# A turned factor made by an identity product in the block inversion of a delta-rule scan

## The chip, the cores and the metric

One program runs on 1 core of one Trainium2 chip. Its engines are TensorE (PE; PEld is its weight load), VectorE (DVE), ScalarE (ACT), GpSimd (POOL) and SyncE (SP), with 16 DMA engines. The metric is the device time of one execution in microseconds, median of the runs.

## The reference, cut to what matters

The program computes two transformer blocks. The change lies in one of three token mixers of the second, a recurrence over time for each head (64 keys, 64 values, 4 heads, two directions):

```
def _rwkv7_scan(r, w, k, v, kk, a):
    def step(S, inp):
        r_t, w_t, k_t, v_t, kk_t, a_t = inp
        sa = -jnp.einsum('nhvk,nhk->nhv', S, kk_t)
        S = S * w_t[:, :, None, :] + sa[..., None] * (kk_t * a_t)[:, :, None, :] + v_t[..., None] * k_t[:, :, None, :]
        return S, jnp.einsum('nhvk,nhk->nhv', S, r_t)
```

The kernel computes it by chunks of 64 tokens. Inside a chunk every token's update depends on those before it, through a triangular 64x64 matrix; its inverse is the "factor" of this case.

## The kernel before, in words

Everything is fp32. `rwkv()` holds the scan. There are 10 tiles of 128 tokens and two directions, so 20 items; an item is a tile in one direction: two chunks of 64 tokens (one in partitions 0 to 63, one in 64 to 127) by 4 heads, eight 64x64 problems. Items use three sets of buffers (`lane`) in turn, each with two PSUM banks given out in turn to the uses named in `Slots`; `sl.free` makes TensorE wait until the use before last of the same bank was read out.

For each item TensorE does, in this order: the gates (`lo`, L2358 and L2359), running sums (`cum`, L2366 and L2368), transposes (`tr`, L2378), Gram products (`gram`, L2390), then the inversion, and then `wt` (L2431) and `ub` (L2439), the products of the factor with keys and values. The inversion starts from 2x2 blocks and doubles the block at each of five levels s = 2, 4, 8, 16, 32. With T the factor of the blocks so far (`TT_`) and A the masked matrix (`am`, made on GpSimd at L2555), a level computes X = A T (`x`, L2402), copies it to SBUF on ScalarE (L2534), multiplies T and X (`tt`, L2412), and subtracts the product on VectorE (L2499). A matmul takes its left factor turned, so the kernel carries T twice, as T and as its transpose (`TT_`, `TN`, side by side in `TTN`), and updates both: `tt` does two sets of eight products at each level but the last.

A 64x64 product uses a quarter of the array: its row half is set by the partitions of its operands, its column half by the partitions of its output. In `x`, `tt`, `x1`, `ub` row half and column half are the same and both halves write one bank. In `gram` and `wt` all four pairings of row half and column half are used, with a bank for each row half.

A second program (`chain`) carries the state over the chunks of an item: `u` (L2608), `dz` (L2618) and, for the 16 items whose outputs are wanted, `end` (L2625 and L2630), with additions on VectorE (L2656, L2662, L2664, L2645, L2673).

The order on each engine comes from `staged`. Each item's program is a generator cut into ticks; in every tick each live item issues one piece, the oldest first. A new item enters every PERIOD = 7 ticks, its chain LONG = 18 ticks after it. All engines keep this order. So in the steady part seven ticks repeat, one period for one item, and TensorE's pieces are (n is the oldest item in the inversion, n+1 and n+2 the next):

- tick a: `wt`, `ub` of n; `tt` of level 1 of n+1
- tick b: `x` of level 2 of n+1; `tr` of n+2
- tick c: `tt` of level 2 of n+1; `gram` 0 of n+2; `u` of the chain
- tick d: `x` of level 3 of n+1; `gram` 1 of n+2; `dz`
- tick e: `tt` of level 3 of n+1; `x` of level 0 of n+2; `u`; `lo` of n+3
- tick f: `x` of level 4 of n+1; `tt` of level 0 and `x1` of n+2; `dz`
- tick g: `tt` of level 4 of n+1; `x` of level 1 of n+2; `end`; `cum` of n+3

Between the scan and what follows, and before it, stands a `gate()`: all engines wait for all others. No bulk load runs beside the scan.

Of the kernel before, what the change touches and what calls it, by code (L numbers as in the profile page):

```python
# [9 lines left out]
ALU = mybir.AluOpType  # L10
# [3 lines left out]
P = 128  # L14
# [264 lines left out]
def program(nc, A, B, out, ar, ps, sems, known, pe, dve, act, pool, sp):  # L279
# [1344 lines left out]
    class Slots:  # L1624
# [630 lines left out]
    def rwkv():  # L2255
# [56 lines left out]
        class lane:  # L2312

            def __init__(self, i):
                self.la2, self.kd, self.bb, self.acs, self.ep, self.em, self.ex = (al(n) for n in (512, 256, 256, 256, 256, 256, 256))
                self.sg, self.aa = self.la2[:, 0:256], self.la2[:, 256:512]
                self.al_, self.be, self.ka, self.rh = (al(256) for _ in range(4))
                self.tr = al(1024)
                self.aT, self.bT, self.kT, self.rT = (self.tr[:, 256 * j:256 * j + 256].rearrange("p (g t) -> p g t", g=2) for j in range(4))  # L2320
                self.AB, self.BQ = al(512), al(768)
                self.AN = self.AB[:, 256:512]
                self.BT, self.QK_, self.QB = (self.BQ[:, 256 * j:256 * j + 256] for j in range(3))
                self.TTN, self.XX = al(512), al(256)
                self.TT_, self.TN = self.TTN[:, 0:256], self.TTN[:, 256:512]
                self.am = [al(256), al(256)]
                self.WT, self.X1, self.UB, self.q1 = (al(256) for _ in range(4))
                self.WTv = z3(self.WT)
                self.gs, self.sc = al(8), al(4)
                self.gsv = self.gs.rearrange("p (g c) -> p g c", g=2)  # L2330
                self.sl = Slots([bank(2 * i), bank(2 * i + 1)])
                for n in range(i, len(items), 3):
                    give = self.sl.give
                    give("lo", n), give("cum", n), give("tr", n, 0), give("tr", n, 1)
                    for q in range(2):
                        give("gram", n, q, 0), give("gram", n, q, 1)
                    for s_ in LEVELS:
                        give("x", n, s_), give("tt", n, s_)
                        if s_ == 2:
                            give("x1", n)  # L2340
                    give("wt", n, 0), give("wt", n, 1), give("ub", n)

        lanes = [lane(i) for i in range(3)]

# [3 lines left out]
        def pre_tensor(e, n):  # L2348
# [42 lines left out]
                op.then_inc(Tn.hit("gram", n, gi), 1)  # L2391
                yield
            for li, s_ in enumerate(LEVELS):
                o = sl.of("x", n, s_)
                sl.free(e, Vn, Sn, "x", n, s_)
                AM = b.am[li % 2]
# [7 lines left out]
                yield  # L2404
                o = sl.of("tt", n, s_)
                sl.free(e, Vn, Sn, "tt", n, s_)
                e.wait_ge(*Sn.at("free", "x", n, s_))
# [5 lines left out]
                op.then_inc(Tn.hit("tt", n, s_), 1)  # L2413
                if s_ == 2:
                    o = sl.of("x1", n)
                    sl.free(e, Vn, Sn, "x1", n)
                    there(e, n)
                    e.wait_ge(*Vn.at("free", "gram", n, 1, 1))
                    for h in range(4):
                        hs_ = slice(64 * h, 64 * h + 64)  # L2420
                        for tp in half:
                            op = e.matmul(o[tp, hs_], b.BT[tp, hs_], v[tp, hs_], start=True, stop=True)
                    op.then_inc(Tn.hit("x1", n), 1)
                yield
            e.wait_ge(*Vn.at("tt", n, 5))
            for c in range(2):
# [3 lines left out]
                    hs_ = slice(64 * h, 64 * h + 64)  # L2430
                    op = e.matmul(sl.of("wt", n, c)[half[h % 2], 64 * (h // 2):64 * (h // 2) + 64], b.al_[tp, hs_], b.TT_[tp, hs_], start=True, stop=True)  # L2431
            op.then_inc(Tn.hit("wt", n), 1)
            o = sl.of("ub", n)
            sl.free(e, Vn, Sn, "ub", n)
            e.wait_ge(*Sn.at("free", "x1", n))
            for h in range(4):
                hs_ = slice(64 * h, 64 * h + 64)
                for tp in half:
                    op = e.matmul(o[tp, hs_], b.TT_[tp, hs_], b.X1[tp, hs_], start=True, stop=True)  # L2439
            op.then_inc(Tn.hit("ub", n), 1)  # L2440
            yield

        def pre_vector(e, n):
# [34 lines left out]
            for gi, grp in enumerate(grams(b, want)):  # L2478
                w_ = len(grp)
                dst = (b.AB, b.BQ)[gi][:, 0:256 * w_].rearrange("p (q g two n) -> p two q g n", q=w_, g=2, two=2)  # L2480
                o_, nc_ = cat[("rm", "rpf" if f else "rpb")[gi]]
                o_ = CONST + o_ + (64 if gi == 0 and not f else 0)
                msk = ar[:, o_:o_ + 64 * w_].rearrange("p (q n) -> p q n", q=w_).unsqueeze(2).broadcast_to([P, w_, 2, 64])
                e.wait_ge(*Tn.at("gram", n, gi))
                for pa in range(2):
                    e.tensor_tensor(dst[:, pa], sl.of("gram", n, gi, pa)[:, 0:P * w_].rearrange("p (q g n) -> p q g n", q=w_, g=2), msk, ALU.mult).then_inc(Vn.hit("free", "gram", n, gi, pa), 1)
                if gi == 0:
                    o_ = CONST + cat["lv1"][0] + (0 if f else 64)
                    lv = ar[:, o_:o_ + 128].rearrange("p (q n) -> p q n", q=2).unsqueeze(2).broadcast_to([P, 2, 4, 64])
                    e.wait_ge(*Vn.own())  # L2490
                    e.tensor_tensor(b.TTN.rearrange("p (q h n) -> p q h n", q=2, h=4), b.AB.rearrange("p (q h n) -> p q h n", q=2, h=4), lv, ALU.mult).then_inc(Vn.hit(), 1)
                    e.wait_ge(*Vn.own())
                    e.tensor_tensor(h64(b.TTN), cm("id64").unsqueeze(1).broadcast_to([P, 8, 64]), h64(b.TTN), ALU.subtract).then_inc(Vn.hit("tt", n, 0), 1)
                yield
            for li, s_ in enumerate(LEVELS):
                yield
                w_ = 512 if s_ < 32 else 256
                e.wait_ge(*Tn.at("tt", n, s_))
                e.tensor_tensor(b.TTN[:, 0:w_], b.TTN[:, 0:w_], sl.of("tt", n, s_)[:, 0:w_], ALU.subtract).then_inc(Vn.hit("free", "tt", n, s_), 1)  # L2499
                Vn.note("tt", n, li + 1)  # L2500
                yield
            yield

        def pre_scalar(e, n):
# [26 lines left out]
            yield  # L2531
            for li, s_ in enumerate(LEVELS):
                e.wait_ge(*Tn.at("x", n, li))
                e.activation(b.XX, sl.of("x", n, s_)[:, 0:256], ACT.Copy).then_inc(Sn.hit("free", "x", n, s_), 1)  # L2534
                yield
                if s_ == 2:
                    e.wait_ge(*Tn.at("x1", n))
                    e.activation(b.X1, sl.of("x1", n)[:, 0:256], ACT.Copy).then_inc(Sn.hit("free", "x1", n), 1)
                yield
            e.wait_ge(*Tn.at("wt", n))  # L2540
            for c, tp in enumerate(half):
                e.activation(b.WTv[:, :, tp], sl.of("wt", n, c)[:, 0:P].rearrange("p (g t) -> p g t", g=2), ACT.Copy, scale=-1.0).then_inc(Sn.hit("free", "wt", n, c), 1)
            e.wait_ge(*Tn.at("ub", n))
            e.activation(b.UB, sl.of("ub", n)[:, 0:256], ACT.Copy, scale=-1.0).then_inc(Sn.hit("free", "ub", n), 1)
            yield

        def pre_gpsimd(e, n):
# [47 lines left out]
        def chain_tensor(e, n):  # L2595
# [4 lines left out]
            yield  # L2600
            for ci, c in enumerate(s.chunks):
                tp = half[c]
                e.wait_ge(*Sn.at("free", "wt", n, 1))
# [32 lines left out]
        def chain_vector(e, n):  # L2636
# [15 lines left out]
            for ci, c in enumerate(s.chunks):  # L2652
                tp = half[c]
                e.wait_ge(*Tn.at("u", n, ci))
                e.wait_ge(*Sn.at("free", "ub", n))
# [1208 lines left out]
```

## Time and profile before

| what | value |
|---|---|
| runs, median (lowest to highest) | 4727.53 us (4726.03 to 4728.73), 3 runs |
| profiled execution | 4730.53 us |
| its span in the trace | 4728.4 us |
| mean granted TensorE clock | 0.941 |
| PE busy | 4203.1 us (89%), 28006 instructions |
| DVE, ACT, POOL busy | 1978.1, 1349.0, 517.5 us |

The profiled execution's own time is its span and 2.13 us around it. One fp32 matmul shows as two MATMUL and two LDWEIGHTS instructions.
### The profile page before, as it was taken

The page shows a single profiled execution, that of the slowest core. Times are in us where ns is not written, and L with a number is a line of the kernel's source. Part 1 is how long each engine was busy: PE and PEld are TensorE (multiplying, and loading weights), DVE is VectorE, ACT ScalarE, POOL GpSimd, SP SyncE. Part 2 cuts the span into 40 slices and gives each one's busy share as a digit, 9 for nine tenths or more (in the row PEclk, how much of TensorE's full clock was granted, in tenths as well). Part 3 has the DMA queues.
Part 4 walks back from the last instruction along what each step waited for, and adds up shares of the span by engine and source line. Part 5 has one row for each costly group of instructions (what it writes and reads, how often), then busy time and mean ns, then how long its engine had stood idle before and what let it go on. Part 6 is the DMA issues. An engine that isn't in the chain of part 4 may idle for free. (4 is left out here: it accounts for less than half of the span.)

```text
span 4728.4 us, 68997 instructions
## 1 busy us (share of the span) xinstructions
PE 4203.1 (89%) x28006; PEld 2447.3 (52%) x28006; DVE 1978.1 (42%) x3941; ACT 1349.0 (29%) x3134; POOL 517.5 (11%) x535
## 2 busy tenths in 40 slices
PE   5999889999998999999997756888698799999994
PEld 2455466644444665355446645767585344443331
DVE  1455256512563664334205665666356222222224
ACT  2125355411244553122113443333132111111110
POOL 0000000000000000000000002222002423222220
PEclk9999999999999999999997877898898899999997
DMA  5122330131323203313011012000304678999995
GB/s 192 52 72 71 119 111 18 63 115 34 97 78 117 91 18 136 143 59 97 28 65 45 2 35 82 3 3 3 116 1 155 236 251 289 320 317 334 333 331 154
DMA packets 199188, 565.69 MB, mean 120 GB/s; under 512 B 24449, under 2 KB 115186, under 8 KB 185426
## 3 DMA queue, kind: packets, MB, share of 16 engines
q1 hardware_dynamic: 162450, 441.90, 25.9%
q0 software_dynamic: 36416, 119.29, 9.2%
q8 instruction: 228, 3.74, 0.3%
q14 instruction: 94, 0.77, 0.1%
HBM read 437.02 MB, written 124.11 MB: 119 GB/s over the span
## 5 line engine op out<-in xcount | busy, mean ns | idle before, releaser
L729 PE MATMUL banks<-arena 128*128 128x512 f32 (+1 forms) x2928 | 1124.5, 541 | 9.8 <-ACT arena L584 5.7
L729 PEld LDWEIGHTS banks<-arena 128*128 128x128 f32 x2928 | 556.3, 192 | 537.4 <-issue 498.0
L3269 PE MATMUL banks<-arena 128*32 128x512 f32 (+2 forms) x2896 | 561.0, 595 | 4.2 <-DMA arena<-in_experts 3.4
L1250 PE MATMUL banks<-arena 128*128 128x256 f32 (+1 forms) x1152 | 377.5, 482 | 18.7 <-DMA arena<-y_d 14.4
L3269 PEld LDWEIGHTS banks<-arena 128*32 128x32 f32 (+2 forms) x2896 | 198.4, 130 | 357.8 <-issue 354.1
L1469 PE MATMUL banks<-arena 96*128 96x512 f32 (+1 forms) x800 | 329.2, 546 | 32.4 <-DMA arena<-k_d 19.9
L1520 DVE TENSOR_REDUCE arena<-banks 128x1 f32<-128x512 f32 (+1 forms) x400 | 226.4, 592 | 293.3 <-PE banks L1469 293.3
L1250 PEld LDWEIGHTS banks<-arena 128*128 128x128 f32 x1152 | 222.2, 194 | 165.4 <-issue 145.7
L3288 PE MATMUL banks<-arena 128*32 128x512 f32 (+2 forms) x1448 | 286.4, 595 | 1.7 <-DVE arena L3318 1.2
L3353 ACT ACTIVATE arena<-banks 128x256 f32<-128x256 f32 x79 | 30.5, 385 | 781.3 <-PE banks L3269 781.3
L3236 POOL DMA_INDIRECT r_d<-arena x125 | 181.5, 1452 | 639.2 <-DVE arena L3318 536.1
L3325 DVE SCALAR_TENSOR_TENSOR arena<-arena,banks 128x256 f32<-128x256 f32 x79 | 38.1, 482 | 494.4 <-ACT arena L3353 494.4
L1573 ACT ACTIVATE arena<-banks,arena 128x512 f32<-128x512 f32 (+1 forms) x400 | 242.1, 616 | 2.2 <-DVE arena L1523 2.2
L1469 PEld LDWEIGHTS banks<-arena 96*128 96x128 f32 x800 | 143.1, 193 | 187.9 <-issue 163.0
L1565 ACT ACTIVATE arena<-banks 128x256 f32<-128x256 f32 (+1 forms) x272 | 132.1, 486 | 302.1 <-PE banks L1477 301.9
L753 ACT ACTIVATE arena<-banks 128x512 f32<-128x512 f32 (+1 forms) x121 | 65.6, 542 | 519.5 <-PE banks L729 519.5
L1262 DVE SCALAR_TENSOR_TENSOR arena<-banks,arena 128x256 f32<-128x256 f32 (+1 forms) x72 | 43.2, 599 | 370.2 <-PE banks L1250 370.2
L3318 DVE TENSOR_TENSOR arena<-banks,arena 128x1024 f32<-128x1024 f32 x79 | 96.8, 1226 | 225.5 <-PE banks L3288 225.5
L1492 PE MATMUL banks<-arena 128*64 128x128 f32 x2624 | 174.6, 277 | 12.1 <-ACT arena L1565 4.5
L1153 DVE SCALAR_TENSOR_TENSOR arena<-arena 128x1296 f32<-128x1296 f32 (+1 forms) x120 | 171.0, 1425 | 3.2
L1477 PE MATMUL banks<-arena 128*128 128x128 f32 x1312 | 169.7, 275 | 0.0
L560 ACT ACTIVATE arena<-arena 128x256 f32<-128x256 f32 (+1 forms) x136 | 62.7, 489 | 372.0 <-DVE arena L536 176.3
(500 smaller groups left out, 5659.5 us busy)
## 6 DMA issues: line engine op xcount, KB each, us to landing
arena<-in_experts SPq DMA_DIRECT2D x64, 3072.0 KB, 13.0
arena<-in_ada_w SPq DMA_DIRECT2D x12, 2048.0 KB, 7.8
arena<-in_w_in SPq DMA_DIRECT2D x23, 1024.0 KB, 5.5
arena<-in_w_mod SPq DMA_DIRECT2D x8, 2048.0 KB, 18.6
arena<-in_w_out SPq DMA_DIRECT2D x6, 2048.0 KB, 11.5
arena<-in_w_in SPq DMA_DIRECT2D x5, 2048.0 KB, 8.6
arena<-in_tokens SPq DMA_DIRECT2D x4, 2048.0 KB, 17.8
arena<-in_w_mod SPq DMA_DIRECT2D x8, 1024.0 KB, 5.0
```

The source lines that it names most:

```text
L729: i = e.matmul(self.out_of(n), lhs, rhs, start=k == 0, stop=k == KT - 1)
L1153: e.scalar_tensor_tensor(z[:, lo:hi], a[:, lo - 15 + j:hi - 15 + j], reg(cw + 2 * j + ft, 1), z[:, lo:hi], ALU.mult, ALU.add).then_inc(Vn. ...
L1250: i = e.matmul(bank(n % 4)[:, 0:nn], w[:, q, :], H[:, q, t0:t0 + nn], start=q == 0, stop=q == KT - 1)
L1469: op = e.matmul(bank(q)[:, 0:P * jn], QT[turn[ti] % 3][:, h, :], KTt[:, h, P * j0:P * (j0 + jn)], start=True, stop=True)
L1477: op = e.transpose(bank(3 + q)[:, P * j:P * j + P], pr[n % 2][:, P * (j0 + j):P * (j0 + j) + P], ident)
L1492: op = e.matmul(b[64 * (h % 2):64 * (h % 2) + 64, 0:P], V[:, j, 64 * h:64 * h + 64], ptr[n % 4][:, P * j:P * j + P], start=j == 0, stop=j ...
L1520: e.tensor_reduce(c[:, o:o + 1], bank(q)[:, 0:P * jn], AX.X, ALU.min).then_inc(Vn.hit("max", n), 1)
L1565: e.activation(ptr[n % 4][:, P * j0:P * (j0 + jn)], bank(3 + q)[:, 0:P * jn], ACT.Copy).then_inc(Sn.hit("turn", n, q), 1)
L1573: e.activation(pr[n % 2][:, P * j0:P * (j0 + jn)], bank(q)[:, 0:P * jn], ACT.Exp, bias=c[:, 3:4], scale=-1.0, accum_out=c[:, 4 + q:5 + q]) ...
L3236: e.indirect_dma_start(r_d[i % 2], bass.IndirectOffsetOnAxis(ap=lists[rows.start][0:rows.stop - rows.start, q, 0:1].bitcast(U32), axis=0), ...
L3269: op = e.matmul(ABK[(q - q0) % 2][rows, :], xT[(q - q0) % 2][:, P * k:P * k + P][:, rows], weights[:, i % SLOTS, 512 * k:512 * k + 512], s ...
L3288: op = e.matmul(OBK[rows, 512 * n:512 * n + 512], hT[(q - q0) % 2][:, P * f:P * f + P][:, rows], weights[:, i % SLOTS, o:o + 512], start=f ...
```

## The change

At each level T is kept once. The turned factor is made anew by eight products of T with a 64x64 identity, in the same PSUM banks as X; one ScalarE copy takes both to `XN`; `tt` is one set of eight products. All of these use the four pairings of row half and column half, one bank for each row half (`banks`; `both` is a view over the two banks). `x1` moves from tick f (after `tt` of level 0) to tick g (behind `x` of level 1), into columns 256 to 511 of the two banks, and is copied by two half-height ScalarE copies ahead of that level's X. `ub` goes into columns 256 to 511 of the banks of `wt`, so it no longer waits for the copies of `wt`; ScalarE waits for `ub` before it copies both, and copies `ub` by halves. The update on VectorE is 256 wide at each level.

```
-                for h in range(4):
-                    hs_ = slice(64 * h, 64 * h + 64)
-                    for tp in half:
-                        op = e.matmul(o[tp, hs_], AM[tp, hs_], b.TT_[tp, hs_], start=True, stop=True)
+                for g in range(2):
+                    for pa in range(2):
+                        hs_ = slice(128 * g + 64 * pa, 128 * g + 64 * pa + 64)
+                        for c, tp in enumerate(half):
+                            op = e.matmul(b.banks[c][half[pa], 128 + 64 * g:192 + 64 * g], b.TT_[tp, hs_], one[tp, :], start=True, stop=True)
+                e.wait_ge(*Gn.at("am", n, li))
+                (the same loops) b.banks[c][half[pa], 64 * g:64 * g + 64], AM[tp, hs_], b.TT_[tp, hs_]
...
-                for lhs, rhs, c0 in ((b.TN, b.XX, 0), (b.XX, b.TN, 256))[0:2 if s_ < 32 else 1]:
-                    for h in range(4):
-                        hs_ = slice(64 * h, 64 * h + 64)
-                        for tp in half:
-                            op = e.matmul(o[tp, c0 + 64 * h:c0 + 64 * h + 64], lhs[tp, hs_], rhs[tp, hs_], start=True, stop=True)
+                for g in range(2):
+                    for c in range(2):
+                        for pa in range(2):
+                            op = e.matmul(b.banks[pa][half[c], 256 + 64 * g:320 + 64 * g], b.factor(c, 2 * g + pa), b.product(c, 2 * g + pa), start=True, stop=True)
...
-            o = sl.of("ub", n)
-            sl.free(e, Vn, Sn, "ub", n)
             e.wait_ge(*Sn.at("free", "x1", n))
...
+                    op = e.matmul(sl.of("wt", n, c)[tp, 256 + 64 * h:320 + 64 * h], b.TT_[tp, hs_], b.X1[tp, hs_], start=True, stop=True)
... (VectorE, start of the inversion and a level)
-                    e.tensor_tensor(h64(b.TTN), cm("id64").unsqueeze(1).broadcast_to([P, 8, 64]), h64(b.TTN), ALU.subtract)
+                    e.tensor_tensor(h64(b.TT_), cm("id64").unsqueeze(1).broadcast_to([P, 4, 64]), h64(b.TT_), ALU.subtract)
-                e.tensor_tensor(b.TTN[:, 0:w_], b.TTN[:, 0:w_], sl.of("tt", n, s_)[:, 0:w_], ALU.subtract)
+                e.tensor_tensor(tt, tt, b.both[:, :, 256:384].rearrange("p two (g n) -> p two g n", g=2), ALU.subtract)
... (ScalarE)
-                e.activation(b.XX, sl.of("x", n, s_)[:, 0:256], ACT.Copy)
+                if s_ == 4:
+                    e.wait_ge(*Tn.at("x1", n))
+                    for c, tp in enumerate(half):
+                        e.activation(b.X1[tp, :], b.banks[c][tp, 256:512], ACT.Copy)
+                e.activation(b.XN.rearrange("p (two n) -> p two n", two=2), b.both[:, :, 0:256], ACT.Copy)
...
+            for c, tp in enumerate(half):
+                e.activation(b.UB[tp, :], sl.of("wt", n, c)[tp, 256:512], ACT.Copy, scale=-1.0)
```

## Rows read from the trace of the kernel before

**Rows 1.** Page: the span in 40 slices, busy tenths of TensorE.

```profile
PE   5999889999998999999997756888698799999994
```

**Rows 2.** Stages: us, busy time (x instructions) of each engine, granted clock, DMA share, GB/s.

```profile
2851.30:3336.30 485.00, 381.56 (x8672) 331.76 (x8672) 289.20 (x637) 167.91 (x360) 114.29 (x132) 0.88 0.05 17
3002.86:3290.29 287.43, 233.60 (x5402) 203.69 (x5401) 179.63 (x397) 101.25 (x216) 72.11 (x84) 0.89 0.01 3
```

**Rows 3.** The line of `wt`, all items: count, duration ns, first and last start.

```profile
L2431 PEld LDWEIGHTS banks<-arena x320: 129/134/136, 2892.0 to 3326.5; 64*64 64x64 f32 x160
```

**Rows 4.** Waits, 2950 to 3300: who waited for whom, us, times, longest.

```profile
PE banks L2439 <- ACT arena L2542: 23.9, 15, 2.2
PE banks L2618 <- DVE arena L2656: 17.3, 14, 1.3
```

**Rows 5.** TensorE's weight loads in time, one period: start, length, line, count, [idle before].

```profile
3099.25 0.32 PEld L2431 LDWEIGHTS banks<-arena 64*64 64x64 f32 x16
3101.21 0.93 PEld L2439 LDWEIGHTS banks<-arena 64*64 64x64 f32 x16 [1.63 <-ACT arena L2542]
3102.01 1.84 PEld L2412 LDWEIGHTS banks<-arena 64*64 64x64 f32 x32
3104.84 0.57 PEld L2402 LDWEIGHTS banks<-arena 64*64 64x64 f32 x16 [0.99 <-issue]
...
3106.76 0.42 PEld L2378 LDWEIGHTS banks<-arena 128*128 128x128 f32 x4 [0.78 <-DVE arena L2470]
...
3110.01 0.82 PEld L2390 LDWEIGHTS banks<-arena 64*64 64x64 f32 x48
3112.26 0.43 PEld L2618 LDWEIGHTS banks<-arena 64*64 64x64 f32 x12 [1.44 <-DVE arena L2656]
...
3116.40 0.54 PEld L2402 LDWEIGHTS banks<-arena 64*64 64x64 f32 x16 [0.33 <-issue]
3116.86 1.02 PEld L2412 LDWEIGHTS banks<-arena 64*64 64x64 f32 x32
...
3118.67 0.60 PEld L2412 LDWEIGHTS banks<-arena 64*64 64x64 f32 x16
...
3123.04 0.32 PEld L2431 LDWEIGHTS banks<-arena 64*64 64x64 f32 x16
```

**Rows 6.** The other engines in the same period.

```profile
3100.12 0.42 DVE L2461 SCALAR_TENSOR_TENSOR arena<-arena,banks 128x256 f32<-128x256 f32 x1 [0.17 <-ACT arena L2518]
3100.58 0.42 ACT L2520 ACTIVATE arena<-arena 128x256 f32<-128x256 f32 x1 [0.49 <-DVE arena L2461]
3100.90 0.42 ACT L2542 ACTIVATE arena<-banks 128x128 f32<-128x128 f32 x2
3104.08 0.69 DVE L2499 TENSOR_TENSOR arena<-arena,banks 128x512 f32<-128x512 f32 x1 [3.54 <-PE banks L2412]
3104.69 0.42 DVE L2466 TENSOR_TENSOR arena<-arena 128x256 f32<-128x256 f32 x1
3107.45 0.60 ACT L2528 ACTIVATE arena<-banks 128x512 f32<-128x512 f32 x1 [0.54 <-PE banks L2378]
3109.93 0.69 DVE L2491 TENSOR_TENSOR arena<-arena 128x512 f32<-128x512 f32 x1
3110.20 0.39 ACT L2534 ACTIVATE arena<-banks 128x256 f32<-128x256 f32 x1 [2.15 <-PE banks L2402]
3110.65 1.10 DVE L2493 TENSOR_TENSOR arena<-arena 128x512 f32<-128x512 f32 x1
3111.78 0.43 DVE L2656 TENSOR_TENSOR arena<-banks,arena 64x256 f32<-64x256 f32 x1
```

**Rows 7.** Stages by granted clock: the same columns as rows 2.

```profile
2400.00:2450.00 50.00, 50.00 (x117) 22.05 (x117) 0.00 (x0) 4.18 (x7) 3.80 (x7) 1.00 0.12 46
3050.10:3053.50 3.40, 1.91 (x40) 1.63 (x38) 1.94 (x5) 1.48 (x6) 1.26 (x2) 0.99 0.00 0
3053.50:3060.30 6.80, 5.97 (x82) 5.37 (x80) 3.12 (x8) 1.77 (x4) 1.60 (x3) 0.50 0.01 4
```

More of the change, by code:

```diff
@@ L2323, in __init__ @@
                 self.BT, self.QK_, self.QB = (self.BQ[:, 256 * j:256 * j + 256] for j in range(3))
-                self.TTN, self.XX = al(512), al(256)
-                self.TT_, self.TN = self.TTN[:, 0:256], self.TTN[:, 256:512]
+                self.TT_, self.XN = al(256), al(512)
+                self.banks = [bank(2 * i), bank(2 * i + 1)]
+                self.both = ps[:, 1024 * i:1024 * i + 1024].rearrange("p (two n) -> p two n", two=2)
                 self.am = [al(256), al(256)]
@@ L2337, in __init__, with product, factor @@
                     for s_ in LEVELS:
[L2338 to L2341, printed above, removed]
+                        give("x", n, s_, 0), give("x", n, s_, 1), give("tt", n, s_, 0), give("tt", n, s_, 1)
+                    give("wt", n, 0), give("wt", n, 1)
+            def product(self, c, h):
+                o = 256 * c + 64 * (h // 2)
+                return self.XN[half[h % 2], o:o + 64]
+            def factor(self, c, h):
+                o = 256 * c + 128 + 64 * (h // 2)
+                return self.XN[half[h % 2], o:o + 64]
         lanes = [lane(i) for i in range(3)]
@@ L2420, in pre_tensor @@
                         hs_ = slice(64 * h, 64 * h + 64)
-                        for tp in half:
-                            op = e.matmul(o[tp, hs_], b.BT[tp, hs_], v[tp, hs_], start=True, stop=True)
+                        for c, tp in enumerate(half):
+                            op = e.matmul(b.banks[c][tp, 256 + 64 * h:320 + 64 * h], b.BT[tp, hs_], v[tp, hs_], start=True, stop=True)
                     op.then_inc(Tn.hit("x1", n), 1)
+                yield
+                for pa in range(2):
+                    sl.free(e, Vn, Sn, "tt", n, s_, pa)
+                for g in range(2):
+                    for c in range(2):
+                        for pa in range(2):
+                            op = e.matmul(b.banks[pa][half[c], 256 + 64 * g:320 + 64 * g], b.factor(c, 2 * g + pa), b.product(c, 2 * g + pa), start=True, stop=True)
+                op.then_inc(Tn.hit("tt", n, s_), 1)
                 yield
@@ L2437, in pre_tensor @@
                 hs_ = slice(64 * h, 64 * h + 64)
-                for tp in half:
-                    op = e.matmul(o[tp, hs_], b.TT_[tp, hs_], b.X1[tp, hs_], start=True, stop=True)
+                for c, tp in enumerate(half):
+                    op = e.matmul(sl.of("wt", n, c)[tp, 256 + 64 * h:320 + 64 * h], b.TT_[tp, hs_], b.X1[tp, hs_], start=True, stop=True)
             op.then_inc(Tn.hit("ub", n), 1)
@@ L2496, in pre_vector @@
                 yield
[L2497 removed]
+                tt = b.TT_.rearrange("p (g two n) -> p two g n", g=2, two=2)
                 e.wait_ge(*Tn.at("tt", n, s_))
[L2499 removed]
+                e.tensor_tensor(tt, tt, b.both[:, :, 256:384].rearrange("p two (g n) -> p two g n", g=2), ALU.subtract).then_inc(Vn.hit("free", "tt", n, s_, 0), 1)
+                Vn.note("free", "tt", n, s_, 1)
                 Vn.note("tt", n, li + 1)
@@ L2533, in pre_scalar @@
                 e.wait_ge(*Tn.at("x", n, li))
-                e.activation(b.XX, sl.of("x", n, s_)[:, 0:256], ACT.Copy).then_inc(Sn.hit("free", "x", n, s_), 1)
+                if s_ == 4:
+                    e.wait_ge(*Tn.at("x1", n))
+                    for c, tp in enumerate(half):
+                        e.activation(b.X1[tp, :], b.banks[c][tp, 256:512], ACT.Copy).then_inc(Sn.hit("free", "x1", n), 1)
+                e.activation(b.XN.rearrange("p (two n) -> p two n", two=2), b.both[:, :, 0:256], ACT.Copy).then_inc(Sn.hit("free", "x", n, s_, 0), 1)
+                Sn.note("free", "x", n, s_, 1)
                 yield
-                if s_ == 2:
-                    e.wait_ge(*Tn.at("x1", n))
-                    e.activation(b.X1, sl.of("x1", n)[:, 0:256], ACT.Copy).then_inc(Sn.hit("free", "x1", n), 1)
                 yield
-            e.wait_ge(*Tn.at("wt", n))
+            e.wait_ge(*Tn.at("ub", n))
             for c, tp in enumerate(half):
-                e.activation(b.WTv[:, :, tp], sl.of("wt", n, c)[:, 0:P].rearrange("p (g t) -> p g t", g=2), ACT.Copy, scale=-1.0).then_inc(Sn.hit("free", "wt", n, c), 1)
-            e.wait_ge(*Tn.at("ub", n))
-            e.activation(b.UB, sl.of("ub", n)[:, 0:256], ACT.Copy, scale=-1.0).then_inc(Sn.hit("free", "ub", n), 1)
+                e.activation(b.WTv[:, :, tp], sl.of("wt", n, c)[:, 0:P].rearrange("p (g t) -> p g t", g=2), ACT.Copy, scale=-1.0).then_inc(Sn.hit("turned", n, c), 1)
+            for c, tp in enumerate(half):
+                e.activation(b.UB[tp, :], sl.of("wt", n, c)[tp, 256:512], ACT.Copy, scale=-1.0).then_inc(Sn.hit("free", "wt", n, c), 1)
             yield
@@ L2602, in chain_tensor @@
                 tp = half[c]
-                e.wait_ge(*Sn.at("free", "wt", n, 1))
+                e.wait_ge(*Sn.at("turned", n, 1))
                 e.wait_ge(*Vn.at("zt", n, ci))
```

24 lines of the change are left out of this document (9 added, 15 removed).

## The prediction

> **What bounds the kernel now.** I read the page's slices first: the change lies in one stage, and the slices say whether other work runs beside it. The scan fills slices 25 to 28 [rows 1]; DMA engines are at 1 to 5% there [rows 2], and a gate stands before and behind the stage, so what it gains or loses goes into the whole time as it is. The stage is 485 us long, TensorE 79% busy (381.56), VectorE 60%, ScalarE 35%, at a mean granted clock of 0.88 [rows 2]. No engine is full; what sets the time is the order of ticks on TensorE with the waits in it. `wt` is issued once for each item, first at 2892.0, last at 3326.5: 19 periods of 22.87 us [rows 3]. The period I work on runs from 3099.25 to 3123.04, 23.79 us [rows 5]; it stands for those with all parts (the first items have no `end`, the last ones fewer neighbours).
>
> The waits name two stops: `ub` for ScalarE's copies of `wt`, 23.9 us in 15 times, and `dz` for VectorE's addition, 17.3 us in 14 [rows 4]. The weight loads in time [rows 5] show the rest. From one tick's first load to the next: a (`wt` to `x` of level 2) 5.59 us; b 2.50, to `tt` at 3107.34, 0.16 behind the last loads of `tr`; c 2.13, to `x` at 3109.47, 0.54 ahead of `gram`; d 3.09, to `tt` at 3112.56, 0.30 behind the first loads of `dz`; e 3.84; f 2.27; g 4.37. The longest is a: `wt` 0.32, idle 1.63, `ub`, `tt`, and then 0.99 idle until VectorE has subtracted.
>
> **What a piece costs.** A load row is x16 for eight products. With one pairing per row half they take 0.54 us (3116.40), in both sets of `tt` 1.02; with all four pairings 0.32 for x16 (`wt`), 0.82 for x48 (`gram`), so 17 to 20 ns an instruction against 32 to 34 [rows 5]. The new pieces are four-pairing ones: identity products 0.30, X 0.30, `tt` 0.30. Nearest rows for them are `wt` and `gram`, same shapes and the same alternation; the other end is the two-pairing 0.54 each, if it isn't the pairings that make those two fast. I take 0.30. A piece's reader starts 0.2 us after its last load (`x` ends with 3110.01, L2534 starts at 3110.20), and TensorE 0.05 after its releaser (L2656 ends at 3112.21, `dz` starts at 3112.26). ScalarE's copy of X goes from 256 columns (0.39) to 512: 0.60 (L2534 and L2528 in [rows 6]); ends 0.39 and 0.76 (two copies). VectorE's subtraction goes from 0.69 to 0.42 (L2499 and L2466 in [rows 6]); ends 0.42 and 0.69, if two banks cost it something. The two operations that start the inversion go from 0.69 and 1.10 to 0.42 and about 0.55 (L2491 and L2493 in [rows 6]); between 0.42 and 1.10 for the second, and half its row is what I take.
>
> **The sum, tick by tick at full clock.** I walk one period and ask in each tick what ends last.
> - a and b, from `wt` to `tt` of level 2. TensorE: `wt` 0.32, `ub` 0.54 right behind (its X1 was copied ticks before), `tt` 0.30, done at 1.16; its subtraction could start at 1.35. VectorE is held by L2461 until 3100.54, 1.29 after `wt` [rows 6], so it subtracts to about 1.8 and `x` of level 2 starts at 1.9, where it was 5.59. Late next is what the idle time of `ub` had covered: the exponential L2520 ends at 1.75, then VectorE makes the factors for `tr`. From L2466 (3104.69) to `tt` (3107.34) it is 2.65 in the trace [rows 5, 6], with the wait of L2378 for VectorE (0.78) in it; that stays. ScalarE meanwhile has the copies of `wt` and now `ub` in halves (0.42 and 0.76, to 2.95), X to 3.55: in time. 1.9 and 2.65 are 4.55, against 8.09: 3.54 less.
> - c: `tt` 0.30, `gram` 0.60, `u` 0.41, two gaps of 0.24 together: 1.55 against 2.13 (0.58 less).
> - d: `gram` ends at 0.90; VectorE from 1.09: masks 0.75, then 0.42 and 0.55 where it had 1.79, then L2656 0.43 to 3.27; `dz` starts at 3.33 and takes 0.54. So `tt` of level 3 starts 3.87 after `tt` of level 2; d is 2.3, against 3.09 (0.77 less). This is the second stop (1.44 idle in [rows 5]), and it stays as a short one.
> - e: VectorE is still behind: `gram` masks 1.02, the four additions and scalings of `dz` 1.44, all 256 wide or less and unchanged, then `u` and `lo`. 3.55 against 3.84 (0.3 less): here TensorE's 0.8 us of saved loads are mostly turned into waiting.
> - f: `lo`, VectorE's addition, the sigmoid on ScalarE and only then the copy of X, now 0.22 longer and no longer covered by 1.02 of `tt` and 0.54 of `x1`: 2.15 against 2.27 (0.1 less).
> - g: TensorE alone: `tt` 0.30, `x` with identity 0.60, `x1` 0.54 (moved here from f), `end` 1.9, `cum` 1.0: 4.4 against 4.37 (nothing). The copies of X1 (two of 0.38) and of X end 1.5 us after `x1`, under the 2.9 us of `end` and `cum`; without that cover they would cost 1.2.
>
> Together 18.5 us. Before, the same period is 23.79 with a slow part in it: two periods earlier the clock was 0.99 while TensorE was busy for 1.91 of 3.40 us (the stop at `ub`), and then 0.50 for 6.8 us [rows 7]. In the period of rows 5 it is `ub` (0.93, not 0.54) and `tt` (1.84, not 1.02) that ran so: 1.2 us. So 22.6 at full clock becomes 18.5: 4.1 less.
>
> **The clock.** TensorE's load time in a period falls from 17.0 us (203.69 over twelve, [rows 2]) to about 14 (each level's `tt` 0.7 less, X with identity 0.06 more) and the period from 22.6 to 18.5, so the busy share hardly moves (about 75% in both). The stop that came before the drop goes, but d and e now hold a stretch as empty. I take the same share at 1.2 GHz as before, 0.22 (twice 1 minus 0.89, [rows 2]). At 1.2 GHz throughout, the loads on the path (some 8.5 us of the 18.5) would take 1.8 times as long (1.84 to 1.02, [rows 5]), 7 us more; at 0.22 that is 1.5. Period after: 20.0, against 23.95 (the 287.43 us of [rows 2] are twelve periods, `wt` to `wt`): 4.0 less. Over 17 periods 68 us; the last two lack `tr` and `cum` and lose mostly the wait of `ub`, 2 us each; the ticks before the first `wt` lose 0.3 each in ten ticks, 3 us. Sum 75. The profiled execution took 4730.53, 3.0 above the median of the runs; 4655.5 there is 4652 at the median.
>
> **A rule against a row.** `ub`'s pairs of loads (row half 0 and 1, one bank) come at the pace of the other two-pairing pieces, 0.54 for x16 at full clock. Columns stream at 427 ns for 512 (50 us over x117, [rows 7]), 53 for 64; sixteen in turn would be 0.85 us. So the row halves ran together in one bank, and a bank for each gives `x1` and `ub` nothing by this row. The Trainium skill, TensorEngine Tiling (Array Packing), Restrictions and Gotchas, says that different row tiles cannot use one PSUM bank at the same time; by that rule `x1` and `ub`, now on two banks, would fall too, to something near 0.30, and with them the time by 0.24 in tick g for each period, 4 us over all (tick a is held by VectorE): 4648. The trace speaks against it.
>
> **The rivals.**
> - The waits take it back: the new pieces run at two-pairing pace, or two-bank reads cost VectorE and ScalarE more. At 0.54 a piece, `tt` is 0.24 longer on the path in c, e and g, X with identity 0.48 in g and half of it in b: about 1.4 us; reads at their other ends (0.27 and 0.16 in two or three ticks) 0.6 more. 2.0 a period, 34 us over 17: 4686. For it: d, e, f already hang on VectorE and ScalarE, and no row shows a read over two banks. Against it: `wt` and `gram` are these very shapes.
> - The scan slows down: the emptier ticks d, e, f keep TensorE's clock at 1.2 GHz. Period 18.5 and 7 times the share at 1.2 GHz; it passes 23.95 from a share of 0.78. At 1.0 it is 25.5, 1.6 more in 17 periods, 27 us, and with head and tail about 4755. For it: a stretch 56% busy came before the drop [rows 7]. Against it: in 287 us with an equal busy share the mean is 0.89 [rows 2]. The Trainium skill, TensorE: Matmul & The Clock Gate, has throttled as the default and activity as what releases it; by that an emptier scan leans this way, and no row here shows how far.
> - No change: the period hangs on something I did not see, such as the fixed order of GpSimd's masks (0.7 to 1.2 each, behind `x`), and only the idle time moves. 4727. The stop at `ub` ends with a known releaser that the change removes, 1.6 us a period, so this is weak.
>
> **Chances and range.** Forecast 0.66 (own range 4625 to 4678: no slow clock at all gives 5.4 times 17 and 7, 4628), the page's rule 0.06 (4648), waits take it back 0.18 (4686), clock 0.05 (4755), no change 0.05. Range 4622 to 4695. A difference of 0.2% (9.5 us) is about what a measurement of this kernel can tell. Faster 0.90, same 0.05, slower 0.05.
>
> **What would show it.** Right: `ub` loads start within 0.1 us of the end of those of `wt`; x32 of `x` in about 0.6 and x16 of `tt` in 0.3 at full clock; `wt` starts 20 us apart; tick a under 2.2 us; the wait of `dz` for VectorE at 0.3 to 0.6; and new waits of `tt` of level 4 for ScalarE. Wrong: x16 at 0.54; a granted clock under 0.8 in the scan; a period over 22; a stop of `x` for GpSimd.

## The result, and the profile after

The changed kernel takes 4703.36 us (median of 20 runs) against 4727.16 for the kernel before (20 runs): 0.995 of its time, 95% interval 0.9936 to 0.9963, so 24 us less (17 to 30). Forecast were 75 less, in a range from 4622 to 4695. The kernel is faster, by a third of what I expected, and lies outside the range. The profiled execution took 4696.97 us.

The slices of TensorE, where [rows 1] has the scan in slices 25 to 28:

```profile
PE   5999899999998999999997765777798799999994
```

The windows of the scan (us, busy time of PE, PEld, DVE, ACT, POOL, then the granted clock): the whole stage, and inside it one period at full clock and a stretch with a low one.

```profile
2851.30:3301.40 450.10, 343.87 (x8988) 286.10 (x8988) 282.09 (x637) 201.84 (x400) 108.51 (x132) 0.83 0.04 15
3174.12:3194.85 20.73, 15.35 (x468) 12.70 (x467) 15.09 (x34) 10.13 (x20) 5.74 (x7) 1.00 0.01 2
3010.40:3065.00 54.60, 46.35 (x1058) 38.78 (x1057) 32.75 (x72) 21.38 (x42) 11.51 (x14) 0.69 0.01 3
```

And the line of `wt`, for [rows 3]:

```profile
L2443 PEld LDWEIGHTS banks<-arena x320: 129/135/223, 2888.5 to 3291.0; 64*64 64x64 f32 x160
```

The stage was 485 us and is 450. `wt` is now issued first at 2888.5 and last at 3291.0, 19 periods of 21.2 us where there were 22.87. The granted clock of the stage fell from 0.88 to 0.83 [rows 2], and from 0.90 to 0.86 between the first and the last `wt`: there are stretches at 1.00, and one of 55 us at 0.69. The one period behind the first that is wholly at full clock takes 20.7 us, where the forecast had 18.5.

What TensorE waits for between 2950 and 3300, against [rows 4] (us, times, longest). The wait of `ub` is gone and that of `dz` (L2631) went from 17.3 to 3.4. Three others are now the longest: `u` (L2621), `tr` (L2387) and the first products of X (the identity products, L2412). The last of them is not new, and the other two were small; before, they were:

```profile
PE banks L2402 <- issue: 12.5, 15, 0.8
PE banks L2378 <- DVE arena L2470: 4.0, 7, 0.6
PE banks L2608 <- ACT arena L2534: 3.1, 7, 0.4
```

And after the change:

```profile
PE banks L2621 <- ACT arena L2549: 15.7, 13, 1.2
PE banks L2387 <- DVE arena L2477: 15.2, 15, 1.2
PE banks L2412 <- DVE arena L2509: 13.7, 16, 2.4
PE banks L2631 <- DVE arena L2669: 3.4, 6, 0.8
```

One period of weight loads, for [rows 5]; most of it is at full clock, but a part of tick c is not (L2399, 0.98 for x32).

```profile
3131.29 0.33 PEld L2443 LDWEIGHTS banks<-arena 64*64 64x64 f32 x16
3131.51 0.54 PEld L2449 LDWEIGHTS banks<-arena 64*64 64x64 f32 x15
...
3133.05 0.35 PEld L2412 LDWEIGHTS banks<-arena 64*64 64x64 f32 x16 [0.74 <-DVE arena L2509]
...
3134.85 0.42 PEld L2387 LDWEIGHTS banks<-arena 128*128 128x128 f32 x4 [1.21 <-DVE arena L2477]
...
3136.64 0.52 PEld L2434 LDWEIGHTS banks<-arena 64*64 64x64 f32 x16 [0.17 <-issue]
3137.46 0.98 PEld L2399 LDWEIGHTS banks<-arena 64*64 64x64 f32 x32 [0.30 <-ACT arena L2539]
...
3144.28 0.41 PEld L2621 LDWEIGHTS banks<-arena 128*64 128x64 f32 x4 [1.32 <-ACT arena L2549]
...
3145.91 0.32 PEld L2412 LDWEIGHTS banks<-arena 64*64 64x64 f32 x16 [0.33 <-issue]
...
3147.98 0.35 PEld L2434 LDWEIGHTS banks<-arena 64*64 64x64 f32 x16 [0.81 <-ACT arena L2549]
...
3152.26 0.32 PEld L2443 LDWEIGHTS banks<-arena 64*64 64x64 f32 x16
```

Line by line against the forecast: `ub` starts behind `wt` without a gap; tick a takes 1.76 us (3131.29 to 3133.05, forecast 1.9); the identity products and X take 0.35 and 0.36 for x16, together 0.59 (3133.05 to 3133.64), `tt` 0.33 to 0.35, all as expected. From `wt` to the level-2 `tt` it is 5.35 us (3131.29 to 3136.64), where the forecast had 4.55. Tick c took 2.96 with its slow part, and 2.05 in the period at full clock (forecast 1.55). `u` waits 1.32 us in tick e, which runs from 3141.58 to 3145.91 (4.33, forecast 3.55). The 0.81 before `tt` of level 4 is the wait for ScalarE that was forecast.

The releasers of `tr` and of the identity products are on VectorE. For `u` the view names a copy of ScalarE (L2549), but that had ended at 3143.76; the program has `u` wait for VectorE's scaling L2658 as well, which ended at 3144.21, and `u` starts at 3144.28. This is what VectorE and GpSimd did in the same period:

```profile
3132.87 0.73 POOL L2579 TENSOR_TENSOR arena<-arena 128x256 f32<-128x256 f32 x1
3133.13 0.75 DVE L2476 TENSOR_TENSOR arena<-arena 128x256 f32<-128x256 f32 x1 [0.19 <-ACT arena L2531]
3133.55 1.77 POOL L2568 TENSOR_TENSOR arena<-arena 128x256 f32<-128x256 f32 x2
3133.80 0.94 DVE L2477 TENSOR_TENSOR arena<-arena 128x256 f32<-128x256 f32 x1
3134.66 0.94 DVE L2478 TENSOR_TENSOR arena<-arena 128x256 f32<-128x256 f32 x1
...
3139.52 1.84 POOL L2568 TENSOR_TENSOR arena<-arena 128x256 f32<-128x256 f32 x2 [4.20 <-DVE arena L2496]
...
3139.94 0.84 DVE L2503 TENSOR_TENSOR arena<-arena 128x256 f32<-128x256 f32 x1
...
3143.20 0.72 POOL L2568 TENSOR_TENSOR arena<-arena 128x256 f32<-128x256 f32 x1 [1.84 <-PE banks L2418]
...
3143.31 0.90 DVE L2658 TENSOR_TENSOR arena<-arena 128x256 f32<-128x256 f32 x1
```

L2476, L2477, L2478 are VectorE's factors for `tr`. Before, each ran by itself and took 0.42 us ([rows 6], where L2466 is the first of them); here each stands beside a GpSimd operation, and they take 0.75, 0.94 and 0.94. L2503 (0.84) and the scaling in tick e (L2658, 0.90) stand beside GpSimd's masks too.

### The profile page after: what moved, and what is told of

Same layout as the page of the kernel before. It is cut to its first block and busy times, and to the rows that moved or that the text cites. A ratio compares the mean times of both kernels' runs of the same rounds, so it can differ in the third digit from the quotient of the medians.

```text
span 4694.9 us, 69667 instructions
## 1 busy us (share of the span) xinstructions
PE 4165.6 (89%) x28326; PEld 2399.5 (51%) x28326; DVE 1972.1 (42%) x3941; ACT 1384.0 (29%) x3174; POOL 512.2 (11%) x535
## 5 line engine op out<-in xcount | busy, mean ns | idle before, releaser
L1469 PE MATMUL banks<-arena 96*128 96x512 f32 (+1 forms) x800 | 329.2, 546 | 32.2 <-DMA arena<-k_d 19.9
```

The costliest lines, as they stand in the source:

```text
L1469: op = e.matmul(bank(q)[:, 0:P * jn], QT[turn[ti] % 3][:, h, :], KTt[:, h, P * j0:P * (j0 + jn)], start=True, stop=True)
```

## The experiments

Theory A, formed from these rows: TensorE's saving is there as forecast, but with the stop at `ub` gone GpSimd's operations fall on VectorE's; VectorE's get twice as long, those on the path hold TensorE, and TensorE's clock drops more often. Rivals are that only the stop at `ub` counted, or that the clock alone took the gain. Ratios are to the kernel before, run on the same chip, and "us less" is worked out from the ratio; the medians alone give up to some 6 us more or less.

**ub_alone.** The kernel before with this edit of the change and no other (its copies and waits on ScalarE as in the change):

```
-            o = sl.of("ub", n)
-            sl.free(e, Vn, Sn, "ub", n)
...
-                    op = e.matmul(o[tp, hs_], b.TT_[tp, hs_], b.X1[tp, hs_], start=True, stop=True)
+                    op = e.matmul(sl.of("wt", n, c)[tp, 256 + 64 * h:320 + 64 * h], b.TT_[tp, hs_], b.X1[tp, hs_], start=True, stop=True)
```

> The kernel before with one edit of the change alone: `ub` is written into columns 256 to 511 of the banks of `wt`, no wait for the copies of `wt`, copies as in the change. Theory A (all parts of the change free TensorE time, and VectorE's collisions with GpSimd and TensorE's clock then take most of it): this edit alone brings a third to a half of the 24 us, 4712 to 4719, as its stop is 1.6 us in 19 periods but the exponential and VectorE's factors are late right behind it. Rival B (the stop at `ub` was the only thing on the path, the inversion's new products bring nothing): as fast as the whole change, 4698 to 4706.

Measured: 4683.61 us, ratio 0.9917 (0.9896 to 0.9938), 39 us less (29 to 49), more than the whole change brings. Both expectations missed: this edit carries the gain, and with the rest of the change on top of it the kernel is slower again. Its line of `wt`, and the window from its first to its last:

```profile
L2431 PEld LDWEIGHTS banks<-arena x320: 129/134/135, 2888.8 to 3277.4; 64*64 64x64 f32 x160
```

```profile
2888.80:3277.20 388.40, 321.32 (x8120) 279.94 (x8121) 278.20 (x592) 155.94 (x347) 107.87 (x124) 0.97 0.01 3
```

20.4 us a period, at a clock of 0.97.

**inversion_alone.** The other half: the changed kernel with the wait at `ub` put back (ScalarE copies `wt` as soon as it is there, as before the change).

```
             e.wait_ge(*Sn.at("free", "x1", n))
+            e.wait_ge(*Sn.at("turned", n, 1))
```

> The changed kernel with the wait at `ub` put back: TensorE issues `ub` only when ScalarE has copied `wt`, as before the change. Theory A (the inversion's new products save TensorE 3.4 us of loads a period, but shift VectorE's work onto GpSimd's and leave TensorE emptier): alone they gain little or lose, 4705 to 4735, with VectorE's operations at 0.76 or more in fewer places, as the stop of 1.6 us is back. Rival E (the two parts are independent and add up: the whole is -24, `ub` alone -42, so this is +18): 4740 to 4750.

Measured: 4733.29 us, ratio 0.9993 (0.9978 to 1.0008): no difference, as theory A has it. Rival E, that the parts add up, is wrong by its number. The window from first to last `wt` and two periods of it at full clock, the stop at `ub`, and VectorE's L2478 (count | busy us, mean ns). The profiled execution took 4713.93 us, 19 less than the median:

```profile
2891.00:3313.30 422.30, 318.14 (x8408) 267.39 (x8409) 246.65 (x591) 185.72 (x367) 97.22 (x124) 0.84 0.01 3
3028.63:3070.11 41.48, 30.31 (x933) 25.00 (x932) 27.34 (x67) 20.50 (x40) 11.37 (x14) 1.00 0.01 3
```

```profile
PE banks L2450 <- ACT arena L2556: 29.9, 15, 3.6
```

```profile
L2478 DVE TENSOR_TENSOR arena<-arena 128x256 f32<-128x256 f32 x14 | 5.9, 419 | 0.0
```

The stop at `ub` is 2.0 us here (29.9 in 15 times), longer than before, and VectorE's factors run in 0.42: with the stop in place they do not meet GpSimd's work. L2504, the second operation that starts the inversion, does (0.84). At full clock a period is 20.7 us, where the prediction has 22.6 for the kernel before; over the window it is 22.2, at a clock of 0.84 against 0.90. So the time that the new products save went into a longer stop and a lower clock.

**narrow_after.** The changed kernel with GpSimd's operations in the scan cut to a few columns, so its masks and bonus products are left out for all others:

```
-                e.tensor_tensor(h64(b.am[li % 2]), h64(b.AN), both4(...), ALU.mult)
+                e.tensor_tensor(h64(b.am[li % 2])[:, :, 0:4], h64(b.AN)[:, :, 0:4], both4(...)[:, :, 0:4], ALU.mult)
...
-                e.tensor_tensor(b.q1, R[:, ti, :], b.kd, ALU.mult)
+                e.tensor_tensor(b.q1[:, 0:16], R[:, ti, 0:16], b.kd[:, 0:16], ALU.mult)
```

> The changed kernel with GpSimd's operations in the scan cut to a few columns (its masks and the products for the bonus are left out for the other columns, so those parts are not computed). Theory A: VectorE's operations that took 0.76 to 0.94 us beside GpSimd fall back to 0.42, some 1.9 us in 19 periods on the path, so 30 to 36 us less than the change: 4667 to 4675. Rival C (the collisions lie beside the path and TensorE's clock alone took the gain): within 8 us of the change, 4695 to 4706.

Measured: 4646.59 us, ratio 0.9834 (0.9816 to 0.9852), 78 us less than before and some 55 less than the change. That is more than the 30 to 36 expected of longer VectorE operations; the clock came back too. Its line of `wt`, its window and five periods of it at full clock, the loads of one period from `wt` to the level-2 `tt`, and VectorE's lines:

```profile
L2443 PEld LDWEIGHTS banks<-arena x320: 128/134/136, 2891.9 to 3240.8; 64*64 64x64 f32 x160
```

```profile
2891.90:3240.60 348.70, 279.38 (x8407) 232.39 (x8408) 229.30 (x591) 183.31 (x366) 33.50 (x124) 0.96 0.01 3
3102.21:3193.68 91.47, 75.61 (x2331) 62.53 (x2331) 64.22 (x166) 50.64 (x100) 9.38 (x35) 1.00 0.02 4
```

```profile
3120.54 0.33 PEld L2443 LDWEIGHTS banks<-arena 64*64 64x64 f32 x16
...
3124.53 0.32 PEld L2434 LDWEIGHTS banks<-arena 64*64 64x64 f32 x16 [0.17 <-issue]
```

```profile
L2503 DVE TENSOR_TENSOR arena<-arena 128x256 f32<-128x256 f32 x15 | 7.4, 491 | 0.5
L2478 DVE TENSOR_TENSOR arena<-arena 128x256 f32<-128x256 f32 x15 | 6.3, 419 | 0.0
```

L2478 is back at 0.42, and so is L2477; L2503 is at 0.49. The period is 18.4 us over the window, the clock 0.96, and at full clock it is 18.3 where the change has 20.7. From `wt` to the level-2 `tt` it is 3.99 us against 5.36 in the change's period at full clock: 1.37 less, as much as the three factors were longer (0.33, 0.52 and 0.52). Tick e is 3.65 against 4.32.

**narrow_before.** The same cut in the kernel before.

> The kernel before with the same GpSimd operations cut (the same parts left out). Theory A: before, only L2470 and L2493 ran beside GpSimd (0.3 to 0.5 us longer each) and the long stop at `ub` lay between: 5 to 15 us less, 4712 to 4722. Rival C: the same as no change, and the same difference as in the changed kernel.

Measured: 4734.18 us, ratio 1.0009 (0.9996 to 1.0023). Not even the 5 us that theory A gave it at the least: in the kernel before, cutting GpSimd's work brings nothing in time. It did shorten something: L2470 fell from 0.68 to 0.42, L2493 from 1.10 to 0.76 and the stop at `dz` from 17.3 to 12.5 us. But the window from first to last `wt` is as long as before (434.5), at a clock of 0.86 where the kernel before has 0.90 in its own:

```profile
2891.90:3326.40 434.50, 358.59 (x8133) 314.95 (x8134) 256.30 (x592) 150.92 (x328) 36.25 (x124) 0.86 0.01 3
```

So it is the net that is nothing; whether a lower clock hides some microseconds of gain this run does not tell.

**narrow_ub.** The same cut in ub_alone.

> The kernel before with the `ub` edit alone and GpSimd's operations cut to a few columns (the masks and bonus products are left out for the others). Theory A: the collisions cost this one less than the change; its period goes from 21.6 to about 20.5, 4655 to 4668, and the rest of the change is worth 10 to 20 us where nothing collides (4647 with it). Rival B (the inversion's new products bring nothing even then): 4640 to 4650, as the change with the same cut.

Measured: 4663.03 us, ratio 0.9841 (0.982 to 0.9862), in theory A's range and not in rival B's. But narrow_after ran on another chip, so the ratios are the ones to compare, and against its 0.9834 the new products are worth 3 us with an interval of about 14 to both sides: not told apart. In the profiled executions the 19 periods took 359.2 us against 348.9.

The traces tell more than the times. One period of ub_alone (its others at full clock take 21.0 to 21.3 behind the first five) and ten of narrow_ub, all at full clock:

```profile
3007.21:3028.22 21.01, 17.44 (x451) 15.13 (x450) 15.47 (x34) 8.70 (x19) 6.02 (x7) 1.00 0.01 3
3000.01:3198.78 198.77, 175.23 (x4502) 151.84 (x4501) 142.94 (x331) 86.88 (x190) 20.57 (x70) 1.00 0.01 3
```

At full clock the collisions cost ub_alone 1.1 us a period (21.0 against 19.9; its L2464 takes 0.80, L2466 0.95, L2491 1.10) and the change 2.4 (20.7 against 18.3). The new products save 1.6 where nothing collides (19.9 against 18.3) and 0.3 where it does. And each version with them was granted less: 0.84 against 0.90 with the stop at `ub`, 0.86 against 0.97 without it, 0.96 against 1.00 with GpSimd's work cut. So two things stand beside the change being slower than ub_alone, dearer collisions and a lower clock; why the clock is lower no run here isolates.

**fill_tr.** The changed kernel with eight products of the identity with itself where TensorE waits for VectorE ahead of `tr`.

```
+                for _ in range((5, 3)[q]):
+                    e.matmul(o[:, 0:P], ident, ident, start=True, stop=True)
                 e.wait_ge(*Vn.at("tr", n, q))
```

> The changed kernel with eight extra 128x128 products of the identity with itself for each item, issued ahead of the transposes where TensorE waits 1.2 and 0.8 us for VectorE, into the bank that the transposes then overwrite. Theory A (part of the gain went to a lower granted clock because the scan got emptier): the products cost nothing where they stand, the granted clock in the scan rises from 0.81 to 0.88 or more, and the time falls by 8 to 20 us, 4684 to 4695. Rival D (the clock is low off the path, or does not answer to this): 4700 to 4715.

Measured: 4703.19 us, ratio 0.9942 (0.9927 to 0.9957), against 0.995 of the change: a difference of 4 us with the intervals overlapping, and in rival D's range. Its window from first to last `wt`:

```profile
2899.20:3294.70 395.50, 324.20 (x8695) 279.03 (x8696) 262.10 (x591) 183.69 (x366) 102.41 (x124) 0.91 0.01 3
```

The clock did rise, to 0.91 from 0.86 in the like window of the changed kernel, and that window is 6.6 us shorter (395.5 against 402.1); but this profiled execution took 4708.60, 12 more than that of the change, with the difference outside the scan, and the median did not follow. So theory A's part on the clock is not shown by this run. What the runs do show: in the 20 executions of the changed kernel mean clock and time go together (0.924 with 4738.30, 0.938 with 4687.84), and in the trace of the changed kernel, over the 13 periods from 2971.38 to 3258.07, the three with 13.7 us at 1.2 GHz took 24.4 to 25.3, those with none or 3.4 us 20.6 to 21.4. That a slow clock lengthens a period and that waiting lowers the clock can both be behind this; how much of the loss is the clock's own stays open.

**masks_g.** The changed kernel, all work done, with GpSimd's masks of levels 2 to 4 made in one go in tick g:

```
-                self.am = [al(256), al(256)]
+                self.am = [al(256) for _ in range(5)]
...
             for li, s_ in enumerate(LEVELS):
                 yield
-                if li < 3:
-                    masked(li + 2)
                 yield
+                if li == 0:
+                    e.wait_ge(*Tn.at("x", n, 1))
+                    masked(2), masked(3), masked(4)
```

> The changed kernel with GpSimd's masks of levels 2 to 4 made together in tick g, where VectorE waits 2.5 us for `end`, into five buffers instead of two; all work is done. Theory A: L2477, L2478 and the scaling in tick e fall from 0.8 to 0.9 back to 0.42, and TensorE's clock rises with it; of the 57 us that cutting GpSimd's work brought, 25 to 45 come: 4658 to 4678. Rival F (the work only collides elsewhere, in tick g or behind it): 4695 to 4706.

Measured: 4650.56 us, ratio 0.9834 (0.9812 to 0.9855), 79 us less than before and 55 less than the change, more than the 25 to 45 expected. The three masks now stand where VectorE waits for `end` (until 3080.87), and L2477 is at 0.41; of the lines above L2476 (0.75) and L2503 (0.84) still meet a GpSimd operation. The line of `wt` gives 18.9 us a period, at a clock of 0.95.

```profile
3078.50 2.09 POOL L2566 TENSOR_TENSOR arena<-arena 128x256 f32<-128x256 f32 x3 [7.23 <-PE banks L2418]
...
3080.87 0.42 DVE L2685 TENSOR_TENSOR arena<-arena,banks 128x256 f32<-128x256 f32 x1 [2.46 <-PE banks L2642]
...
3083.57 0.75 DVE L2476 TENSOR_TENSOR arena<-arena 128x256 f32<-128x256 f32 x1 [0.19 <-ACT arena L2531]
3084.24 0.41 DVE L2477 TENSOR_TENSOR arena<-arena 128x256 f32<-128x256 f32 x1
```

```profile
L2443 PEld LDWEIGHTS banks<-arena x320: 128/134/224, 2888.0 to 3247.3; 64*64 64x64 f32 x160
```

**masks_g_before.** The same move in the kernel before.

> The kernel before with only GpSimd's masks of levels 2 to 4 made together in tick g. Theory A: there the stop at `ub` keeps GpSimd's operations and VectorE's apart, so moving them gives nothing, as cutting them gave nothing: within 8 us of the kernel before. Rival H (GpSimd's place costs every version the same): 30 to 50 us less.

Measured: 4734.32 us, ratio 1.0013 (0.9996 to 1.0029): nothing, as theory A has it. As in narrow_before the clock between the first and the last `wt` is 0.86, not 0.90.

**masks_g_ub and masks_g_again.** The same move in ub_alone, beside masks_g on one chip.

> The kernel before with the `ub` edit and GpSimd's masks moved, without the inversion's new products. Theory A: the new products are worth something once nothing collides, 5 to 20 us: 4655 to 4670 where masks_g has 4650. Rival B (they bring nothing): as masks_g, within 4 us.

> The kernel of masks_g once more, on the same chip as masks_g_ub, to compare the two: 0.983 of the kernel before.

Measured: 4662.24 us, ratio 0.9855 (0.9833 to 0.9877), and 4658.61 us, ratio 0.9837 (0.9816 to 0.9858). The new products are worth 4 us by the medians and 9 by the ratios, within the intervals; in time it is not settled. At full clock it is: 20.3 us a period in masks_g_ub (182.4 in nine) and 18.9 in masks_g (75.7 in four), with a clock of 1.00 and 0.95 over the window. The line of `wt` in masks_g_ub, 19.4 us a period:

```profile
L2431 PEld LDWEIGHTS banks<-arena x320: 128/134/136, 2888.9 to 3257.1; 64*64 64x64 f32 x160
```

**p6_masks.** masks_g with `PERIOD, LONG = 6, 16`.

> The kernel of masks_g with an item started every 6 ticks instead of 7 and its chain after 16 instead of 18. Theory A: TensorE has 14 us of loads and the chain of releases is shared by six ticks, not seven; a period of 17 to 19 us against 19 to 20, 4630 to 4665. Rival G: the releases between VectorE and ScalarE, not the number of ticks, set the period: within 5 us of masks_g or slower.

Measured: 4647.84 us, ratio 0.9814 (0.9795 to 0.9833), not told apart from masks_g. That is what rival G says (within 5 us), and it is in theory A's range too: the period is 18.5 us against 18.9, at a clock of 0.92 against 0.95. Whether the releases alone are the bound is not shown.

**all_moved.** masks_g with the other two overlaps taken apart: the mask of level 0 waits for VectorE's first factor (L2498 here), the bonus products stand behind the factors for `tr`, their sum goes to tick g.

```
+                e.wait_ge(*Vn.at("tr", n, 1))
                 e.tensor_tensor(b.q1, R[:, ti, :], b.kd, ALU.mult)
...
-            e.wait_ge(*Vn.at("free", "gram", n, 0, 1))
+            e.wait_ge(*Vn.at("tt", n, 0))
```

> The kernel of masks_g with the other two overlaps moved: the mask of level 0 waits until VectorE has made the first factor, and the bonus products go behind VectorE's factors for `tr`, their sum to tick g. All work is done. Theory A: L2503 falls from 0.84 to 0.45 and L2476 from 0.77 to 0.42, 0.7 us a period on the path: 10 to 14 us less than masks_g. Rival F: the operations collide with others of VectorE or delay `x` of level 0: within 4 us or slower.

Measured: 4640.31 us, ratio 0.9798 (0.9779 to 0.9816), 95 us less than before by the ratio (89 by the medians), the fastest of all. masks_g_again on the same chip took 18 us more, where 10 to 14 were expected. The line of `wt` gives 18.4 us a period in a profiled execution that is the slowest of the five (4657.77), and the lines that met GpSimd before are back near 0.42 (L2467 and L2469, which now meet the masks in tick g, are at 0.49 and 0.48):

```profile
L2443 PEld LDWEIGHTS banks<-arena x320: 129/135/223, 2892.5 to 3242.4; 64*64 64x64 f32 x160
```

```profile
L2476 DVE TENSOR_TENSOR arena<-arena 128x256 f32<-128x256 f32 x15 | 6.4, 426 | 2.9 <-ACT arena L2531 2.9
L2498 DVE TENSOR_TENSOR arena<-arena 128x256 f32<-128x256 f32 x15 | 6.4, 425 | 0.5
```

## Why the prediction was wrong

Right: the direction; the stop at `ub` as the largest single piece; the pace of 0.3 for the four-pairing pieces (measured 0.32 to 0.36); ticks d, f and g at full clock, within 0.15 us; that `dz`'s stop stays as a short one; that `tt` of level 4 would wait for ScalarE. A bank for each row half gave `x1` nothing: 0.59 for x16, 0.54 in [rows 5] for the like of it. So the row decided against the rule of the Trainium skill, TensorEngine Tiling (Array Packing), Restrictions and Gotchas, that the forecast had weighed there. Two-bank reads cost nothing: L2509 takes 421 ns in the changed kernel, as forecast. The sum at full clock, 18.5, comes out as 18.3 where GpSimd stays out of the way, but in part by luck: there a and b take 3.99 and not 4.55, and c takes 2.06 and not 1.55, because `gram` waits 0.49 us for ScalarE's copy of `tr`.

The step that failed is the one for ticks a and b, and after it d and e: "From L2466 (3104.69) to `tt` (3107.34) it is 2.65 in the trace [...]; that stays", and in e "the four additions and scalings of `dz` 1.44, all 256 wide or less and unchanged". I took VectorE's durations from a period in which most of its operations ran alone and moved them 3.5 us earlier. GpSimd's were not moved with them in my sum; yet its bonus products follow L2469 (3131.56) and its masks follow them in program order, so with tick a cut from 5.59 to 1.76 they land on L2476 to L2478. I named GpSimd only as a reason for no change, with its masks as something TensorE might wait for. It was never waited for; it made VectorE slower.

The warning stood in the rows. L2493 took 1.10 beside GpSimd, L2491 of the same width 0.69 [rows 6]; I read the difference as the operation's own and halved it to 0.55, where it measured 0.84. The Trainium skill, SBUF — State Buffer, section SBUF: two separate sides, says that VectorE, in an operation with two SBUF inputs, and GpSimd take one shared port pair by an exclusive lock held for the whole instruction. The trace agrees: the operations with one input in PSUM (L2509, 0.42, and L2669, 0.43) are not longer beside GpSimd, those with two SBUF inputs go from 0.42 to 0.75 to 0.94, and a mask beside them from 0.72 to 0.89 (1.77 for x2). Against narrow_after, in the shown period L2476 lost 0.33, L2477 and L2478 0.52 each, L2503 0.35 and L2658 0.48: 2.2 us together, and at full clock a period lost 2.4 (20.7 against 18.3).

The account: forecast 75 less, measured 24, so 51 missing. narrow_after and masks_g give it back (55 and about the same), each with the clock back at 0.96 or 0.95. At full clock the period is 20.7 us where the forecast had 18.5; 2.2 us in 17 periods are 38, if all periods lose as much. The rest, some 13, goes with the clock, whose share in the scan I had left as it was (0.88, measured 0.83), and this split is an estimate. That the scan got emptier and the clock fell was my rival for a slower kernel, at 5%; it came in part, and as a companion of the first failure: at the same TensorE work and with no collisions (narrow_after) the clock is higher than before.

The range failed on the upper side because its upper cases were priced from TensorE's pace and two-bank reads; no case had VectorE slower.

## What to carry to other kernels

When a change pulls work on one engine forward, every other engine's work behind it moves too: lay the new times of VectorE and GpSimd side by side before taking a duration from the old trace, and look in the old trace for the same operation at two durations. GpSimd's operations on SBUF cost no time here while a long stop kept them apart from VectorE's, and the stop's removal put them on the path; moving them into a stretch where VectorE waits for PSUM took nothing but more buffers. And try each half of a change alone: here one half gave 39 us, the other none, both together 24, and a move of three GpSimd operations, worth nothing before the change, 55 more. When the granted clock differs between two versions, compare periods that were at full clock: the medians did not tell the new products' 1.6 us a period, those periods did.

## What the runs showed that I had not expected

- A VectorE operation on two SBUF operands of 128x256 fp32 takes 0.42 us alone and 0.75 to 0.94 beside a GpSimd operation that takes 0.72 alone; with one operand in PSUM it takes 0.42 either way.
- The same eight products at 64x64 cost 0.54 us over two pairings of row and column half, and 0.32 to 0.36 over four; the bank of each row half made no difference to the first.
- TensorE's granted clock between the first and the last `wt` was 0.86 with the change and 0.96 with the same TensorE work and nothing waiting on slowed VectorE operations (narrow_after).
- The versions in which TensorE has less to do were granted less in each of four pairs: 0.84 against 0.90, 0.86 against 0.97, 0.96 against 1.00, 0.95 against 1.00. These are one trace each; the mean clocks of their other executions point the same way (0.931 against 0.939 for the first pair, 0.934 against 0.946 for the second).
